# Where ten chunks of layer two's modulation are computed: all in layer one's attention, or some in its routing

## The chip, the cores and the metric

The kernel runs on one core of a Trainium2 chip. The metric is the device time of one execution in microseconds; lower is better. The kernel before takes 2189.89 us (median of 3 runs, 2189.32 to 2190.16). The profile comes from one further execution on the same core.

## The reference, cut to what matters

Two blocks of two layers each run one after the other; the change lies in the first block. Its layer takes 256 latent tokens `xl` and 256 context tokens `xc` of width 1024 and, for each of the two streams, six modulation vectors of width 1024:

```python
sh1, sc1, g1, sh2, sc2, g2 = split(silu(c) @ ada_w + ada_b)        # latent; ada_w is 1024 x 6144, one per layer
csh1, csc1, cg1, csh2, csc2, cg2 = split(silu(c_ctx) @ ada_w + ada_b)
hl = rmsnorm(xl, norm1_g) * (1 + sc1) + sh1
...
a_l = mla_latent(...)   # 6 heads over 512 keys (context and latent)
b_l = swa_latent(...)   # 6 heads over 512 keys, windowed, with a sink
cv_l = short_conv(...)
xl = xl + g1 * (concat([a_l, b_l, cv_l]) @ w_o)
xl = xl + g2 * ec_ffn(rmsnorm(xl, norm2_g) * (1 + sc2) + sh2, ...)
# layer one alone also does the same for xc: 12 heads over its own 256 keys, and its own experts
```

`ec_ffn` takes a softmax over 16 experts for each token, lets each expert choose its 32 best tokens of each stream, and runs gate, up and down matrices (1024 x 512, 1024 x 512, 512 x 1024) on them. `c` and `c_ctx` don't depend on the layers, so layer two's modulation can be computed at any time before layer two uses it. All is in float32.

## The kernel before, in words

Activations lie with the channels on the 128 partitions. Weights come in chunks of 2 MB (1024 x 512) through one ordered list, `stream` (lines 385 to 431). SyncE issues their loads in the order `load_order` (lines 433 to 438, 3084 to 3118), each when the chunk that held its slot before has been read by TensorE. There are three slots in `ring` and one in `cst`; a new chunk takes the one whose chunk is oldest in the list. A few experts' matrices have slots of their own: the first expert's down matrix (`STORE_SLOT`) and the second's gate matrix (`GATHER_SLOT`) go into parts of `arena` that are free from the end of layer one's attention on. `load_order` puts these two ahead of the modulation chunks 8 and 9 of layer two.

A modulation chunk i of layer l is 512 of the 6144 columns of `ada_w`. `rows_tensor` (line 612) multiplies it with the two conditions as eight products in four column groups, into rows of bank 7, which `take` keeps for this. The chunks are gathered in groups, for layer two (0 to 5), (6 to 9), (10, 11). After a group's last chunk, `rows_scalar` copies the bank out, `ada_tensor` turns the rows into columns with four products, and `ada_vector` adds the bias. While bank 7 is in use, `take` rotates over seven banks instead of eight (`rotating`).

In layer one's attention (`hybrid_tensor`, line 1074) the 12 latent and the 12 context heads run in one loop, `attend_tensor` (line 874). A step i of it on TensorE is: the scores of head i+1; what `between` (here `ada`, line 1134) puts there; in odd steps the products with the values of heads i-3 and i-2; the turning of head i-1's probabilities. VectorE's order in a step (`attend_vector`) is: maxima of head i, normalisation of head i-1, copy of half of head i-2's turned probabilities, then its part of `ada`. ScalarE takes the exponentials and the other half. Heads 0 to 11 have 512 keys, 12 to 23 have 256. `ADA_AT` says at which heads a chunk stands: for layer two's chunks 0 to 5 these are 12, 14, ..., 22; layer two's own attention has chunks 10 and 11 at heads 3 and 7.

After the attention come the output products with `w_o` (two chunks), then the routing in `moe_tensor` (line 1576). There TensorE makes the router's logits, turns tokens (`htok`), turns the affinities (`affT`), and VectorE selects the 32 best tokens of each expert and numbers them (`pos`, lines 1668 to 1675); the positions are turned (`posT`), and from them the selection matrices and 16 gather products (`gather_tensor`) are made; then the experts begin. Chunks 6 to 9 of layer two stand in this routing: 6 before the affinities are turned, 7 to 9 before the positions are, the column product after the gather. Layer two's routing has no chunks; `keep_busy(5)` (line 315) puts ten products there whose result nobody reads. `keep_busy(pe, n)` is 2n products of 128 x 128 with 256 columns.

Of the kernel before, what the change touches and what calls it, by code (L numbers as in the profile page):

```python
# [29 lines left out]
NE, CAP, FF = 16, 32, 512  # L30
# [175 lines left out]
def program(nc, A, out, book):  # L206
    ctx = ExitStack()
    with ctx:
# [78 lines left out]
        turn, rotating = [0], [7]  # L287
# [27 lines left out]
        def keep_busy(pe, n):  # L315

            b = take(pe, "idle", turn[0])
            for _ in range(2 * n):
                mm(b[:, 0:2 * P], ones, cst[:, 0:2 * P], 0, 1)
            holder[(turn[0] - 1) % rotating[0]] = None  # L320
# [52 lines left out]
        ADA_FIRST = 4  # L373
        ADA_LATE = 12
        ADA_GROUPS = ((0, ADA_FIRST, ADA_LATE), (0, 6, 10, ADA_LATE))
        ADA_AT = ((12, 14, 16, 18, 20, 22), (3, 7))

        def ada_slot(l, i):

# [9 lines left out]
        def ada_chunk(l, i):  # L389
            w_chunk(A["ada_w"][l, :, i * 512:(i + 1) * 512], KD, 512)  # L390
# [4 lines left out]
        for l in range(L):  # L395
            for c, (a, b) in enumerate(IN1):
                w_chunk(A["w_in"][l, :, a:b], KD, b - a)
                for i in ada_after(l, c):
                    ada_chunk(0, i)
            for i in range(6) if l == 0 else range(10, ADA_LATE):  # L400
                ada_chunk(1, i)
            for i in range(2):
                w_chunk(A["w_o"][l, :, i * 512:(i + 1) * 512], KD, 512)
            for i in range(6, 10) if l == 0 else ():
                ada_chunk(1, i)
            for e in range(NE):
                run_chunk(l, e, "gate", A["exp_w_gate"][l, e], KD, FF)
                run_chunk(l, e, "up", A["exp_w_up"][l, e], KD, FF)
                stream.append((A["exp_w_down"][l, e].rearrange("(h p b) n -> p h b n", h=2, b=2), FF // P, D))
                settle(homes_of(l, e, "down"))  # L410
            last_expert.append(len(stream) - 1)
# [19 lines left out]
                settle([*range(RING), DOWN_SLOT])  # L431

        load_order = list(range(len(stream)))
        experts_at = last_expert[0] - 3 * NE + 1
        early = [experts_at + 2, experts_at + 3]
        load_order[experts_at - 2:experts_at + 4] = early + [experts_at + i for i in (-2, -1, 0, 1)]
        first = last_expert[L - 1] - 3 * NE + 1
        load_order[first:first + 13] = [first + i for i in (0, 1, 7, 8, 2, 4, 5, 6, 9, 10, 3, 12, 11)]

# [172 lines left out]
        def rows_tensor(pe, l, i):  # L612
            first, n = ada_group(l, i)
            w, r = next_weights(pe), i - first
            if r == 0:
                take(pe, "mods_rows", l, first)
            o = COND_AT - 2 * r
            for k in range(KD):
                g = 32 * (k % 4)
                last = PE.matmul(banks[7][g:g + 32, :], cond32[:, k, o:o + 32], w[:, k, :], start=(r == 0 and k < 4), stop=(r == n - 1 and k >= 4))  # L620
            last.then_inc(*tensor.mark("mods_rows", l, i))
            chunk_read()
# [10 lines left out]
        def ada_tensor(pe, l, i):  # L633
            first, n = ada_group(l, i)
            if i < first + n - 1:
                return
            pe.wait_ge(*scalar.at("mods_rows", l, first))
            b = take(pe, "mods", l, first)
            for m in range(4):
                last = mm(b[:, 2 * n * m:2 * n * (m + 1)], group_rows(l, first)[:, m * P:(m + 1) * P], C("pick")[:, 0:2 * n], 0, 1)  # L640
            last.then_inc(*tensor.mark("mods", l, first))
# [934 lines left out]
        def moe_tensor(pe, l):  # L1576
            NS = 2 if l < L - 1 else 1
            T = NS * S
            routed = take(pe, "router", l)

            def route(s, ks):

                sl = slice(s * S, (s + 1) * S)
                for k in ks:
                    pe.wait_ge(*vector.at("raw", ("n2", l, s), k))
                    g = 32 * (k % 4)
                    last = PE.matmul(routed[g:g + 32, sl], wide_rtr[:, l, k, :], gained(l, s, k), start=k < 4, stop=k >= 4)
                return last

            for s in range(NS - 1):  # L1590
                route(s, range(KD))
            route(NS - 1, range(KD - 1))
            route(NS - 1, (KD - 1,)).then_inc(*tensor.mark("router", l))
            token_mean_tensor(pe, l, NS - 1)
            tokens_left = [2 * j + half for half in range(2) for j in range(2 * NS - 2, 2 * NS)]
            htok_tensor(pe, l, tokens_left[0])
            pe.wait_ge(*vector.at("router", l))
            b = take(pe, "logits", l)
            for j in range(2):
                for s in range(NS):  # L1600
                    o = 32 * j + 16 * s
                    last = mm(b[:, o:o + NE], logits[:, s * S + j * P:s * S + (j + 1) * P], C("pick")[:, 0:NE], 0, 1)
            last.then_inc(*tensor.mark("logits", l))
            for i in tokens_left[1:]:
                htok_tensor(pe, l, i)
            if NS == 2:
                rotating[0] = 7
                rows_tensor(pe, 1, 6)
            pe.wait_ge(*vector.at("aff", l))
            b = take(pe, "affT", l)  # L1610
            for j in range(2):
                last = PE.transpose(b[0:32, j * P:(j + 1) * P], aff[:, j].rearrange("p s e -> p (s e)"), ident)
            last.then_inc(*tensor.mark("affT", l))
            if NS == 2:
                for i in range(7, 10):
                    rows_tensor(pe, 1, i)
            else:
                keep_busy(pe, 5)
            pe.wait_ge(*vector.at("pos", l))
            b = take(pe, "posT", l)  # L1620
            for j in range(2):
                last = PE.transpose(b[:, j * 32:(j + 1) * 32], pos[:, j * P:(j + 1) * P], ident[0:32, 0:32])
            last.then_inc(*tensor.mark("posT", l))

            pe.wait_ge(*scalar.at("htok", l, 2 * NS - 1, 1))
            for s in range(NS):
                pe.wait_ge(*vector.at("sel", l, s, 0))
                for k in range(KD if NS == 2 else 3):
                    gather_tensor(pe, l, s, k, 0)
            if NS == 2:  # L1630
                ada_tensor(pe, 1, 9)
                rotating[0] = 8
                pe.wait_ge(*vector.at("sel", l, NS - 1, 1))
            for e in range(NE):
                expert_tensor(pe, l, e)
            pe.wait_ge(*scalar.at("expert_down", l, NE - 1))
            pe.wait_ge(*vector.at("expert_down", l, NE - 1))
            for s in range(NS):
                for d in range(KD):
                    scatter_tensor(pe, l, 3, s, d)  # L1640
            tensor.close(("moe", l))

        def moe_vector(dve, l):
            NS = 2 if l < L - 1 else 1
# [42 lines left out]
                    gather_vector(dve, l, s, k, 0)  # L1687
            dve.wait_ge(*vector.now("sel"))
            if NS == 2:
                ada_vector(dve, 1, 9)  # L1690
                shift_columns_vector(dve)
            for e in range(NE):
                expert_vector(dve, l, e)
# [9 lines left out]
        def moe_scalar(act, l):  # L1703
            NS = 2 if l < L - 1 else 1
            token_root_scalar(act, l, NS - 1)
            SC.activation(warmed, eps, ACT.Exp).then_inc(*scalar.mark("warm"))
            late_tokens = [2 * j + half for half in range(2) for j in range(2 * NS - 2, 2 * NS)]
            htok_scalar(act, l, late_tokens[0])
            a = aff[:, :, 0:NS, :]
            act.wait_ge(*vector.at("logits", l))  # L1710
            SC.activation(a, a, ACT.Exp).then_inc(*scalar.mark("aff_exp", l))
            for i in late_tokens[1:]:
                htok_scalar(act, l, i)
            act.wait_ge(*scalar.now("warm"))
            SC.activation(warmed, eps, ACT.Silu).then_inc(*scalar.mark("warm"))
            if NS == 2:
                rows_scalar(act, 1, 9)
            for s in range(NS):
                for k in range(1, KD, 2):
                    gather_scalar(act, l, s, k, 0)  # L1720
            for e in range(NE):
                expert_scalar(act, l, e)
            SC.activation(warmed, eps, ACT.Sqrt).then_inc(*scalar.mark("warm"))
            if NS == 2:
                unscaled_scalar(act)
            for d in range(KD):
                squares_scalar(act, NS * S, after_moe(l), d, vector.at("scattered", l, NS - 1, d))
            join(scalar, act, ("moe", l))
# [1434 lines left out]
```

## Time and profile before

| | us |
|---|---|
| median of the runs | 2189.89 |
| the profiled execution | 2189.6 |
| its span, first to last instruction | 2187.8 |
| TensorE busy | 2040.3 (93%) |
| VectorE busy | 922.2 (42%) |
| ScalarE busy | 451.7 (21%) |

Engines in the rows: PE is TensorE, DVE VectorE, ACT ScalarE, SP SyncE, whose DMA queue is SPq. A float32 product shows as two records. Starts are us from the span's beginning. A timeline row is: start, duration, engine, line, operation, what it writes and reads, its shape, the count of records, and in brackets the idle time before it with what ended it. The ends of TensorE's records are modelled. PEclk is the granted clock as a share of 2.4 GHz.

### The profile page before, as it was taken

How to read it: one execution, taken by the hardware profiler on the slowest of the kernel's cores; microseconds unless marked ns; L12 is line 12 of the kernel's file. 1: busy time of each engine (PE TensorE's matmuls, PEld its weight loads, DVE VectorE, ACT ScalarE, POOL GpSimd, SP SyncE). 2: the span in 40 equal slices, each digit the busy share in tenths (PEclk: the TensorE clock that was granted, in tenths of full speed). 3: DMA queues.
4: the chain of work that ended last, by engine and by line, in shares of the span. 5: the costliest groups of instructions: out<-in, count | busy, mean ns of one | idle time of the engine just before them, and what ended most of it. 6: DMA issues, size and time to landing. Idle time of an engine off the chain costs nothing.

```text
span 2187.8 us, 32669 instructions
## 1 busy us (share of the span) xinstructions
PE 2040.3 (93%) x14109; PEld 1589.6 (73%) x14109; DVE 922.2 (42%) x1888; ACT 451.7 (21%) x993; POOL 89.0 (4%) x89
## 2 busy tenths in 40 slices
PE   6999999999899997669999999999999998999998
PEld 3444586655565575447878878999987888889998
DVE  2137723232337531214454414566325543246662
ACT  3004512111223421001332112100013411210001
POOL 1000010000010000000001100000100011000000
PEclk9999999999999999889999999999999999999999
DMA  9751537999933479996333124455552331344462
GB/s 370 252 194 45 197 137 283 387 425 426 412 117 141 164 288 425 423 424 248 117 115 116 39 95 144 153 186 145 164 173 78 116 116 39 113 146 162 138 175 76
DMA packets 182145, 435.70 MB, mean 199 GB/s; under 512 B 6346, under 2 KB 72818, under 8 KB 166130
## 3 DMA queue, kind: packets, MB, share of 16 engines
q1 hardware_dynamic: 180864, 431.19, 53.4%
q8 instruction: 113, 1.85, 0.4%
q10 hardware_dynamic: 1138, 2.41, 0.3%
q14 instruction: 30, 0.25, 0.0%
HBM read 432.53 MB, written 1.05 MB: 198 GB/s over the span
## 4 chain that ended last, share of the span: by engine, by line
PE 82%; DMA 11%; DVE 4%; issue 1%; ACT 1%; ACTq 0%; DVEq 0%
PE bank L284 77%; DMA ring<-in_exp_w_up 5%; DMA ring<-in_exp_w_gate 2%; PE bank L620 2%; DMA ring<-in_exp_w_down 1%; PE bank L889 1%; DMA cst<-in_exp_w_up 1%; DMA ring<-in_w_in 1%; PE bank L1053 1%; DMA arena<-in_x 1%; DVE arena L838 0%; DVE arena L943 0%; ACT arena L843 0%; PE bank L541 0%; PE bank L1566 0%
## 5 line engine op out<-in xcount | busy, mean ns | idle before, releaser
L284 PE MATMUL bank<-h,ring 128*128 128x256 f32 (+2 forms) x3296 | 722.7, 377 | 8.6 <-DMA ring<-in_w_in 2.2
L284 PEld LDWEIGHTS bank<-h,ring 128*128 128x128 f32 x3296 | 579.5, 191 | 133.7 <-issue 60.2
L284 PE MATMUL bank<-arena 128*128 128x128 f32 (+11 forms) x3528 | 454.1, 325 | 45.4 <-DMA arena<-in_exp_w_up 11.3
L284 PEld LDWEIGHTS bank<-arena 128*128 128x128 f32 (+5 forms) x3528 | 343.6, 170 | 133.6 <-issue 53.8
L284 PE MATMUL bank<-arena,ring 128*128 128x128 f32 (+1 forms) x1704 | 267.9, 317 | 1.0 <-PE bank L284 1.0
L284 PEld LDWEIGHTS bank<-arena,ring 128*128 128x128 f32 x1704 | 245.9, 191 | 19.6 <-PE bank L284 1.8
L843 ACT ACTIVATE arena<-bank 128x256 f32<-128x256 f32 (+6 forms) x225 | 99.8, 463 | 496.9 <-PE bank L284 474.1
L284 PE MATMUL bank<-ring,arena 128*32 128x128 f32 (+1 forms) x1600 | 123.2, 355 | 28.5 <-DMA ring<-in_exp_w_up 16.5
L838 DVE COPY arena<-bank 128x512 f32<-128x512 f32 (+6 forms) x88 | 49.9, 569 | 211.1 <-PE bank L284 144.8
L284 PEld LDWEIGHTS bank<-ring,arena 128*32 128x32 f32 (+1 forms) x1600 | 86.1, 134 | 67.7 <-DMA ring<-in_exp_w_up 21.3
L687 POOL TENSOR_TENSOR arena<-arena 128x256 f32<-128x256 f32 (+1 forms) x53 | 46.5, 877 | 1437.0 <-ACT arena L674 1205.1
L284 PE MATMUL bank<-h,arena 128*128 128x128 f32 (+2 forms) x640 | 102.4, 318 | 2.6 <-ACT arena L1557 2.6
L284 PEld LDWEIGHTS bank<-h,arena 128*128 128x128 f32 (+1 forms) x640 | 80.2, 177 | 13.2 <-issue 4.8
L674 ACT ACTIVATE arena<-x 128x256 f32<-128x256 f32 (+1 forms) x80 | 34.8, 458 | 247.7 <-DVE x L2574 86.8
L2729 DVE TENSOR_TENSOR arena<-arena,bank 128x256 f32<-128x256 f32 (+1 forms) x140 | 53.3, 392 | 75.2 <-PE bank L284 74.4
L1557 ACT ACTIVATE arena<-bank 32x512 f32<-32x512 f32 (+1 forms) x64 | 30.8, 481 | 217.3 <-PE bank L284 216.9
L1545 DVE COPY arena<-bank 32x512 f32<-32x512 f32 (+1 forms) x64 | 35.7, 558 | 89.1 <-PE bank L284 88.7
L284 PE MATMUL bank<-h,cst 128*128 128x256 f32 (+1 forms) x224 | 62.8, 441 | 0.0
L843 ACT ACTIVATE h<-bank 128x256 f32<-128x256 f32 (+1 forms) x60 | 24.4, 406 | 156.9 <-PE bank L284 128.8
L284 PEld LDWEIGHTS bank<-h,cst 128*128 128x128 f32 x224 | 42.4, 190 | 19.7 <-issue 14.7
L969 ACT ACTIVATE arena<-bank,stat 128x512 f32<-128x512 f32 (+1 forms) x88 | 51.2, 587 | 8.5 <-DVE stat L931 8.5
L1538 DVE TENSOR_TENSOR rstd<-rstd,bank 128x128 f32<-128x128 f32 x16 | 4.6, 289 | 111.1 <-PE bank L284 111.1
(377 smaller groups left out, 1725.0 us busy)
## 6 DMA issues: line engine op xcount, KB each, us to landing
ring<-in_w_in SPq DMA_DIRECT2D x32, 2048.0 KB, 7.9
ring<-in_exp_w_up SPq DMA_DIRECT2D x21, 2048.0 KB, 14.9
ring<-in_ada_w SPq DMA_DIRECT2D x18, 2048.0 KB, 10.2
ring<-in_exp_w_gate SPq DMA_DIRECT2D x16, 2048.0 KB, 13.9
ring<-in_exp_w_down SPq DMA_DIRECT2D x16, 2048.0 KB, 16.0
ring<-in_w_ffn_gate SPq DMA_DIRECT2D x10, 2048.0 KB, 7.8
ring<-in_w_ffn_up SPq DMA_DIRECT2D x10, 2048.0 KB, 7.9
arena<-in_exp_w_down SPq DMA_DIRECT2D x9, 2048.0 KB, 17.5
```

What stands on the lines that cost most here:

```text
L284: return PE.matmul(o, lhsT, rhs, start=(k == 0), stop=(k == n - 1))
L620: last = PE.matmul(banks[7][g:g + 32, :], cond32[:, k, o:o + 32], w[:, k, :], start=(r == 0 and k < 4), stop=(r == n - 1 and k >= 4))
L674: SC.activation(squared(T, tag, k), x[:, k, s * S:s * S + T], ACT.Square).then_inc(*scalar.mark("squares", tag, k))
L687: nc.gpsimd.tensor_tensor(squared(T, tag, 0), squared(T, tag, 0), squared(T, tag, k), ALU.add).then_inc(*gpsimd.mark("summed", tag))
L838: V.tensor_copy(dst, src).then_inc(*vector.mark(*key))
L843: SC.activation(dst, src, func, **kw).then_inc(*scalar.mark(*key))
L889: last = PE.transpose(b[:, k * P:(k + 1) * P], prob[i % 2][:, j, k * P:(k + 1) * P], ident)
L969: SC.activation(prob[i % 2][:, j, 0:nk], bank("scores", tag, i, j)[:, 0:nk], ACT.Exp, bias=nm[:, j:j + 1], scale=scale, accum_out=sm[:, j: ...
L1053: PE.matmul(sums[i][:, 0:S], w[:, k, i * P:(i + 1) * P], unscaled[:, k, :], start=k == 0, stop=False)
L1545: last = V.tensor_copy(yst[32 * q:32 * q + 32, g % 2, s, 512:1024] if NS == 2 else yst[32 * q:32 * q + 32, g % 2, 0, 512 + 256 * s:768 + 2 ...
L1557: last = SC.activation(yst[32 * q:32 * q + 32, g % 2, s, 0:512] if NS == 2 else yst[32 * q:32 * q + 32, g % 2, 0, 256 * s:256 + 256 * s], ...
L2729: V.tensor_tensor(o, a, part_of(bank("product", l, n, p), i), ALU.add).then_inc(*vector.mark("product" if free else "partial", l, n, p))
```

## The change

Layer two's chunks 0 to 9 all stand in layer one's attention, at heads 4, 6, ..., 22. With the groups as they are, the column products come at head 15 (chunks 0 to 5) and head 23 (6 to 9). The chunks' loads come in the same order ahead of the two `w_o` chunks, and the reordering of the first experts' loads goes. The routing of layer one has dummies in their place, `keep_busy(2)` before the affinities are turned and `keep_busy(5)` before the positions are, and rotates over eight banks.

```diff
-        ADA_AT = ((12, 14, 16, 18, 20, 22), (3, 7))
+        ADA_AT = ((4, 6, 8, 10, 12, 14, 16, 18, 20, 22), (3, 7))
...
-            for i in range(6) if l == 0 else range(10, ADA_LATE):
+            for i in range(10) if l == 0 else range(10, ADA_LATE):
                 ada_chunk(1, i)
             for i in range(2):
                 w_chunk(A["w_o"][l, :, i * 512:(i + 1) * 512], KD, 512)
-            for i in range(6, 10) if l == 0 else ():
-                ada_chunk(1, i)
...
         load_order = list(range(len(stream)))
-        experts_at = last_expert[0] - 3 * NE + 1
-        early = [experts_at + 2, experts_at + 3]
-        load_order[experts_at - 2:experts_at + 4] = early + [experts_at + i for i in (-2, -1, 0, 1)]
...
             if NS == 2:
-                rotating[0] = 7
-                rows_tensor(pe, 1, 6)
+                keep_busy(pe, 2)
             pe.wait_ge(*vector.at("aff", l))
...
-            if NS == 2:
-                for i in range(7, 10):
-                    rows_tensor(pe, 1, i)
-            else:
-                keep_busy(pe, 5)
+            keep_busy(pe, 5)
             pe.wait_ge(*vector.at("pos", l))
...
             if NS == 2:
-                ada_tensor(pe, 1, 9)
-                rotating[0] = 8
                 pe.wait_ge(*vector.at("sel", l, NS - 1, 1))
...
             if NS == 2:
-                ada_vector(dve, 1, 9)
                 shift_columns_vector(dve)
...
-            if NS == 2:
-                rows_scalar(act, 1, 9)
```

## Rows read from the trace of the kernel before

**Rows 1.** The page, chain of waits: shares of the span by engine.

```profile
PE 82%; DMA 11%; DVE 4%; issue 1%; ACT 1%; ACTq 0%; DVEq 0%
```

**Rows 2.** Windows: stretch, length, busy PE, PEld, DVE, ACT, POOL; PEclk, DMA share, GB/s.

```profile
368.00:370.00 2.00, 2.00 (x22) 1.32 (x20) 0.00 (x0) 0.18 (x1) 0.00 (x0) 1.00 0.00 0
405.00:436.00 31.00, 30.75 (x221) 19.51 (x219) 8.40 (x16) 5.30 (x11) 0.00 (x0) 1.00 1.01 426
```

**Rows 3.** Waits of TensorE from 366 to 600 us: total, times, longest.

```profile
PE bank L284 <- DMA ring<-in_exp_w_up: 6.1, 5, 2.9
PE bank L284 <- DMA cst<-in_exp_w_up: 1.6, 2, 1.2
```

**Rows 4.** Timeline of TensorE, layer one's attention: products with the values, a column product.

```profile
210.00 1.95 PE L284 MATMUL bank<-arena 128*64 128x256 f32 x16 [0.27 <-DVE arena L838]
...
218.00 1.95 PE L284 MATMUL bank<-arena 128*64 128x256 f32 x16 [0.19 <-DVE arena L838]
...
226.01 1.95 PE L284 MATMUL bank<-arena 128*64 128x256 f32 x16 [0.19 <-DVE arena L838]
...
234.01 1.95 PE L284 MATMUL bank<-arena 128*64 128x256 f32 x16 [1.23 <-DVE arena L838]
...
271.83 1.06 PE L284 MATMUL bank<-cst,arena 128*128 128x12 f32 x8
```

**Rows 5.** Timeline of TensorE, layer two's attention, a chunk (L620) at head 7.

```profile
717.36 1.95 PE L284 MATMUL bank<-arena 128*64 128x256 f32 x16 [0.27 <-DVE arena L838]
...
725.10 1.92 PE L620 MATMUL bank<-cst,arena 128*32 128x512 f32 x16
726.95 1.95 PE L284 MATMUL bank<-arena 128*64 128x256 f32 x16
...
736.74 1.95 PE L284 MATMUL bank<-arena 128*64 128x256 f32 x16 [1.07 <-DVE arena L838]
```

**Rows 6.** Timeline of TensorE, layer one's routing, to the column product.

```profile
342.22 1.92 PE L620 MATMUL bank<-ring,arena 128*32 128x512 f32 x16
344.08 0.40 PE L1612 MATMUL bank<-cst,stat 128*32 128x128 f32 x2
...
349.86 0.31 PE L1622 MATMUL bank<-cst,rstd 32*128 32x32 f32 x2
351.33 7.58 PE L284 MATMUL bank<-arena 128*128 128x256 f32 x34 [1.16 <-issue]
...
365.22 0.95 PE L284 MATMUL bank<-cst,late 128*128 128x8 f32 x8
```

**Rows 7.** Timeline of VectorE there, first and last of the selection.

```profile
344.51 0.42 DVE L1670 MAX8 stat<-bank 32x8 f32<-32x256 f32 x1 [1.42 <-PE bank L1612]
...
349.39 0.41 DVE L1675 TENSOR_TENSOR rstd<-rstd 32x256 f32<-32x256 f32 x1
```

**Rows 8.** Timeline of TensorE, layer two's routing: dummies, positions turned, gather.

```profile
786.68 4.48 PE L284 MATMUL bank<-cst 128*128 128x256 f32 x20
792.22 0.31 PE L1622 MATMUL bank<-cst,rstd 32*128 32x32 f32 x2 [1.06 <-DVE rstd L1675]
793.42 3.04 PE L284 MATMUL bank<-arena 128*128 128x128 f32 x16 [0.89 <-issue]
```

**Rows 9.** Window in that gather, columns as in rows 2.

```profile
795.00:796.00 1.00, 1.00 (x6) 1.00 (x6) 0.35 (x1) 0.16 (x1) 0.00 (x0) 0.50 0.05 16
```

**Rows 10.** Timeline of TensorE, work after waits: two experts' up, products with the values.

```profile
554.88 5.36 PE L284 MATMUL bank<-ring,arena 128*64 128x256 f32 x32 [2.91 <-DMA ring<-in_exp_w_up]
...
584.23 3.67 PE L284 MATMUL bank<-ring,arena 128*64 128x256 f32 x32 [1.21 <-DMA ring<-in_exp_w_up]
...
744.74 1.95 PE L284 MATMUL bank<-arena 128*64 128x256 f32 x16 [2.10 <-DVE arena L838]
```

**Rows 11.** Timeline of SyncE's DMA queue, the third expert's gate matrix.

```profile
369.82 0.33 SPq L3086 DMA_DIRECT2D ring<-in_exp_w_gate  x1
```

## The prediction

> **What bounds the kernel now.** The page's chain of waits comes first: TensorE holds 82% of it and DMA 11% [rows 1]. So a microsecond of TensorE work is worth a microsecond wherever no other engine ends last, and the DMA share has to be placed. The windows and the waits of TensorE place it: from 405 to 436 us the DMA engines are 1.01 busy, and from 366 to 600 us, the experts of layer one, TensorE waits 6.1 + 1.6 us for two of the weight groups [rows 2, 3]. The change lies ahead of that, in the first attention (202 to 277 us) and the first routing (337 to 366 us). The timeline of TensorE there is the third view. In the attention, a pair of heads takes 8.01 us (218.00 to 226.01), and TensorE's only waits are those in front of the products with the values: 0.27, 0.19, 0.19 and 1.23 us, all put down to VectorE's copy of the turned probabilities [rows 4]. So both engines are nearly full there; the reader is to see that there is little room for more TensorE work. In the routing TensorE has no wait until the probabilities' positions are done, then 1.16 us [rows 6].
>
> **The change, part by part.** Times are set against the profiled execution, 2189.6 us (span 2187.8 and 1.8 around it); the median of the runs is 2189.89, so a forecast for one serves for the other within 0.3 us.
>
> *Four row chunks more in the attention.* `ADA_AT` now gives chunks 0 to 3 to heads 4, 6, 8 and 10, and 4 to 9 to heads 12 to 22, which had six chunks already. So heads 12 to 22 keep their TensorE work, and four times one chunk is added to the earlier heads. One chunk is 16 records and holds TensorE from 342.22 to 344.08, 1.86 us [rows 6]. What of it is hidden is the wait in front of the values. The best row for it lies in layer two, whose first heads are the same and where one chunk sits at head 7 (725.10): the pair of heads from 717.36 to 726.95 takes 9.59 us, against 8.01 for the same pair in layer one [rows 4, 5]. That is +1.58 a chunk. In layer two the chunk is put before the values, here (even heads) before the turning; I followed VectorE's order by hand: its copy for the values then ends about 1.1 us before TensorE gets there, so TensorE bounds the pair in both places. Three chunks (heads 4, 6, 8): 3 x 1.58 = 4.74. The fourth, at head 10, falls into the pair with the 1.23 us wait, where the keys become half as long: 1.86 - 1.23 = 0.63. Sum +5.4 us. Bounds: nothing hidden, 4 x 1.86 = 7.4; all hidden, 0. I take 5.4, since layer two's row is the same work.
>
> *The products that turn rows into columns.* Before, one stands at the attention's end (1.06 us) and one at the end of the routing's gather (0.95 us) [rows 4, 6]. After, both stand in the attention, at heads 15 and 23. So +0.95 there and -0.95 in the routing: 0. A cost may hide in it: VectorE waits for the product before it goes on to the next scores, and behind it stand that head's maximum and normalisation, for which TensorE's next turning waits. In layer two, where such a product stands at head 8, the next wait is 1.07 instead of 0.19 us [rows 4, 5], so 0.88 lost. At head 15 the keys are half as long and the next head has a chunk in front of its turning, which gives VectorE 1.86 us to catch up. So I take 0, and keep 0.9 as the bound; no reason is seen for a gain.
>
> *The routing.* Four chunks leave it and dummies come. The first chunk (1.86 us) becomes 4 products, 8 records. Layer two's routing has the longer dummy, 20 records in 4.48 us [rows 8], so 8 take 1.8: -0.1 us until the affinities are turned. The other three chunks end at 349.86, where the positions are turned; VectorE's selection, from 344.51 to 349.39 + 0.41 = 349.80, ends there too [rows 6, 7], so that path stays whole and the dummy of 4.5 us ends 1 us before it. Sum -0.1 us; at most -0.2.
>
> *The clock.* After the change TensorE has an idle us before the positions are turned and then the 1.16 us before the gather, where before only the latter stood [rows 6]. Layer two's routing has just that shape: dummies to 791.2, waits of 1.06 and 0.89 us with 0.31 us of work between, and the granted clock is 0.50 in 795 to 796, the 1.2 GHz level [rows 8, 9]. What a fall costs is read at 554.88, where after a wait of 2.91 us 32 records took 5.36 us, and at 584.23, where the same took 3.67 [rows 10]: 1.7 us. Against it: the 2.10 us wait at 744.74 was followed by 16 records in the full-clock time of 1.95 [rows 10], as at 218.00. The gather after the routing is bound by TensorE, so a fall counts in full. Bounds 0 and 1.7; I take 1.7, since layer two's routing is the nearest row. The Trainium skill, "TensorE: Matmul & The Clock Gate" (HAM oscillation), warns that waits between bursts of matmuls let the array fall to half rate, so that each following burst starts slow. By that rule the sum would be +7.0, and by the row at 744.74 alone +5.3. The two falls in the trace agree with it, the wait at 744.74 does not.
>
> *The loads.* The four ring slots that held chunks 6 to 9 during the routing are free earlier, so the first two experts' weights are loaded before the routing and not in it; two loads out of order lose their special place but still wait for the end of the attention. From the third expert on nothing moves: its gate matrix goes into the slot that the first expert's gate matrix leaves, and is issued when TensorE has read that (369.82) [rows 11]. The DMA engines are at 0.00 in 368 to 370 [rows 2], so no backlog of the routing's loads reaches into this. So the DMA-bound stage starts from the same event, has the same work, and moves by as much as TensorE comes late. 0 us; the bound below is the loss of all DMA waits, in the rivals. The chunks for heads 4 to 10 lie in their slots before the attention, as those for heads 12 to 18 do now; SyncE's queue meets the attention's end, which releases the first expert's down matrix, in the same place of its order or later, and nothing behind it is needed before the routing.
>
> *Banks.* The attention takes one bank more, the routing one more in sum, and in the routing eight rotate instead of seven. A take waits for what it held seven or eight takes ago, which has been read by then. 0; bounds by the smallest and largest waits for VectorE among the rows, 0.2 and 1.2 us at one place, of either sign.
>
> Sum: 5.4 + 0 - 0.1 + 1.7 = +7.0, so 2196.6 us; 2194.9 without the clock's fall.
>
> **The rivals.**
>
> *The clock holds* (28%). The dummies do their work, the two short waits don't pull the clock down: 2189.6 + 5.3 = 2194.9. For: the 2.10 us at 744.74. Against: the like-built routing of layer two.
>
> *The loads run ahead* (7%), the case on the other side. If having the two experts' weights in SBUF earlier lets the stream get ahead of TensorE, the DMA waits go, 6.1 + 1.6 us, and with them the clock's fall at 555, 1.7. That is -9.4 + 5.3 = -4.1 (and less if the clock falls in the routing): 2185.5. It decides once the third expert's first load is issued before TensorE has read the first expert's gate. The Trainium skill, "DMA: Bandwidth & Descriptors" (Rules for kernel authors), speaks for it: issue a DMA early and wait late. For it in the trace: DMA is full from 405 on, so any load finished sooner would count. Against: the slot rule above, with the idle DMA at 368 to 370.
>
> *The chunks are hidden* (10%). TensorE's ends are modelled, so its real idle time in the first heads could be larger than 0.2 us a pair, and most of the four chunks fit: between 2189.5 and 2193. Against: layer two's pair of 9.59 us.
>
> *Everything is paid* (5%). No wait covers a chunk, the product at head 15 delays VectorE as in layer two: 7.4 + 0.9 - 0.1 + 1.7 = +9.9, 2199.5.
>
> **How the numbers follow.** The forecast has 50%, the rivals 28, 7, 10 and 5. The predicted time is that of the forecast, 2196.6. The range 2193.0 to 2199.0 holds the forecast, the holding clock with the banks' 1.2 us, and part of the last; it leaves out the hidden chunks and the loads ahead, 17%, and a little of the last. No change that a measurement can tell is 0.2%, 4.4 us. Slower: 50 + 25 (of the 28; its lower edge lies within 4.4 us) + 5 = 80%. Same: 3 + 10 + 2 (of the 7) = 15%. Faster: 5%.
>
> **What would show it.** In the profile after: pairs of heads from 202 to 226 of some 9.6 us with no wait before the values, and head 12's scores some 5.4 us later; the end of the attention 6.3 us later; from there to the gather's end 1 us less, or about the same with a granted clock near 0.50 in its first 3 us; the third expert's gate matrix issued when the first one's is read; TensorE's waits for the experts' loads near 8 us as before. The prediction is wrong if the pairs stay at 8 us, if these waits vanish, or if the experts take longer or shorter by more than a microsecond.

## The result, and the profile after

The changed kernel takes 2192.68 us (median of 13 runs, 2190.81 to 2196.51), the kernel before 2188.26 on the same chip (13 runs, 2183.32 to 2190.16). The ratio is 1.0025, with a 95% interval of 1.0017 to 1.0033: 5.5 us slower, between 3.7 and 7.2 (the medians alone differ by 4.4). The forecast of +7.0 us lies inside, near the upper end. As an absolute time 2192.68 is 3.9 us below the forecast of 2196.6 and 0.3 below its range, 2193.0 to 2199.0; 1.6 us of that is the kernel before, which here takes 2188.26 and not 2189.89. Set against the kernel before, the range is +3.1 to +9.1, and +5.5 lies in it. The profiled execution took 2193.0 us, its span is 2191.2.

The first view of the profile after is TensorE's timeline in layer one's attention; line numbers of the changed kernel are five or more lower (L615 is `rows_tensor`).

```profile
216.73 1.93 PE L615 MATMUL bank<-ring,arena 128*32 128x512 f32 x16
218.58 1.09 PE L884 MATMUL bank<-cst,arena 128*128 128x128 f32 x8
219.61 3.86 PE L284 MATMUL bank<-arena 64*128 64x512 f32 x20
223.40 1.09 PE L884 MATMUL bank<-cst,arena 128*128 128x128 f32 x8
224.42 1.98 PE L284 MATMUL bank<-arena 64*128 64x512 f32 x4
226.33 1.92 PE L615 MATMUL bank<-ring,arena 128*32 128x512 f32 x16
...
235.93 1.92 PE L615 MATMUL bank<-cst,arena 128*32 128x512 f32 x16
...
250.68 1.92 PE L615 MATMUL bank<-ring,arena 128*32 128x512 f32 x16
...
253.89 0.96 PE L284 MATMUL bank<-cst,arena 128*128 128x12 f32 x8
...
257.17 0.70 PE L284 MATMUL bank<-arena 96*128 96x256 f32 x2 [0.28 <-ACT arena L964]
257.80 1.92 PE L615 MATMUL bank<-ring,arena 128*32 128x512 f32 x16
```

From chunk to chunk a pair of heads takes 9.60 us, and the products with the values follow the scores with no wait: they are in one group of 20 records at 219.61, where [rows 4] had 0.19 us of idle time in front of them. After the new column product at 253.89 a small wait for ScalarE appears at 257.17.

The same view in the routing, and a window in its gather (columns as in [rows 2]):

```profile
349.12 1.89 PE L284 MATMUL bank<-cst 128*128 128x256 f32 x8
350.85 0.38 PE L1606 MATMUL bank<-cst,stat 128*32 128x128 f32 x2
351.07 4.48 PE L284 MATMUL bank<-cst 128*128 128x256 f32 x20
356.62 0.31 PE L1612 MATMUL bank<-cst,rstd 32*128 32x32 f32 x2 [1.07 <-DVE rstd L1663]
358.08 9.02 PE L284 MATMUL bank<-arena 128*128 128x256 f32 x34 [1.16 <-issue]
```

```profile
359.00:360.00 1.00, 1.00 (x4) 0.75 (x3) 0.99 (x3) 0.00 (x0) 0.00 (x0) 0.50 0.00 0
```

The dummies end, TensorE waits 1.07 and 1.16 us, and the gather's first 34 records take 9.02 us instead of 7.58 [rows 6], with a granted clock of 0.50, the 1.2 GHz level. Below, such a stretch is called a fall of the clock. Of the experts that follow, the waits and the load that the prediction named:

```profile
PE bank L284 <- DMA ring<-in_exp_w_up: 6.0, 5, 1.8
PE bank L284 <- DMA cst<-in_exp_w_up: 1.6, 2, 1.2
```

```profile
377.22 0.33 SPq L3071 DMA_DIRECT2D ring<-in_exp_w_gate  x1
```

The waits are those of [rows 3] in sum (6.0 for 6.1, and 1.6), and the third expert's gate matrix is issued 7.4 us later than in [rows 11], as late as TensorE is.

For the comparison of all runs the profiles are cut into stages by starts on TensorE's timeline. In the kernel before these are 195.01 (first turning of probabilities in layer one's attention), 277.19 (first output product), 351.33 (gather), 366.10 (first expert), 595.62 (layer two's first product), 702.23 (first turning in layer two's attention), 751.93 (its first output product) and 998.09 (after its experts); the last stage goes to the span's end. The 106.6 us from layer two's first product to its attention are the same in all profiles and left out; the column "attention and rest of layer two" contains "attention two". Lengths in us:

| | attention one | to the gather | gather | experts one | attention two | attention and rest of layer two | block two |
|---|---|---|---|---|---|---|---|
| before | 82.18 | 74.14 | 14.77 | 229.52 | 49.70 | 295.86 | 1189.7 |
| before, again | 82.15 | 74.14 | 14.77 | 228.73 | 53.00 | 296.61 | 1189.9 |
| after | 89.05 | 73.76 | 15.42 | 228.41 | 52.95 | 295.76 | 1186.9 |
| after, again | 89.05 | 73.76 | 13.98 | 228.78 | 51.37 | 296.56 | 1186.9 |
| no products | 83.61 | 73.76 | 15.67 | 228.94 | 51.21 | 295.65 | 1188.5 |
| fuller dummies | 89.05 | 73.76 | 13.99 | 229.37 | 52.95 | 296.08 | 1191.5 |
| late loads | 89.07 | 73.76 | 13.98 | 228.77 | 52.95 | 296.36 | 1190.3 |
| pure delay | 89.16 | 73.92 | 14.78 | 228.53 | 52.96 | 295.97 | 1190.0 |
| chunks in waits | 80.78 | 74.26 | 13.99 | 228.51 | 47.16 | 291.30 | 1189.7 |
| waits and dummies | 80.78 | 74.25 | 13.99 | 228.86 | 47.15 | 292.14 | 1188.4 |

### The profile page after: what moved, and what is told of

Read it like the earlier page. It is cut to its first block, busy times and chain, and to the rows that moved or that the text cites. A ratio compares the mean times of both kernels' runs of the same rounds, so it can differ in the third digit from the quotient of the medians.

```text
span 2191.2 us, 32725 instructions
## 1 busy us (share of the span) xinstructions
PE 2045.6 (93%) x14137; PEld 1590.4 (73%) x14137; DVE 922.4 (42%) x1888; ACT 450.8 (21%) x993; POOL 88.9 (4%) x89
## 3 DMA queue, kind: packets, MB, share of 16 engines
q8 instruction: 113, 1.85, 0.4%
## 4 chain that ended last, share of the span: by engine, by line
PE 83%; DMA 10%; DVE 4%; ACT 1%; issue 1%; ACTq 0%; DVEq 0%
PE bank L284 78%; DMA ring<-in_exp_w_up 4%; DMA ring<-in_exp_w_gate 2%; PE bank L615 2%; DMA ring<-in_exp_w_down 1%; DMA cst<-in_exp_w_up 1%; PE bank L884 1%; DMA ring<-in_w_in 1%; PE bank L1048 1%; DMA arena<-in_x 1%; ACT arena L838 0%; DVE arena L833 0%; DVE arena L938 0%; PE bank L536 0%; PE bank L1561 0%
## 5 line engine op out<-in xcount | busy, mean ns | idle before, releaser
L284 PE MATMUL bank<-arena 128*128 128x128 f32 (+11 forms) x3528 | 449.4, 320 | 40.1 <-DMA arena<-in_exp_w_gate 7.9
L284 PEld LDWEIGHTS bank<-arena 128*128 128x128 f32 (+5 forms) x3528 | 337.7, 167 | 128.4 <-issue 56.0
L284 PE MATMUL bank<-cst,arena 128*64 128x256 f32 (+6 forms) x472 | 42.3, 364 | 11.2 <-DMA cst<-in_exp_w_gate 5.8
```

Source lines behind the costliest of these rows:

```text
L284: return PE.matmul(o, lhsT, rhs, start=(k == 0), stop=(k == n - 1))
```

## The experiments

The theory: the change costs what the four chunks take from TensorE in the first twelve heads beyond the waits that they fill, plus a fall of the clock in the routing; all after it, the DMA-bound experts too, moves by as much. The rivals: the loads, now earlier, pay back or cost something; the routing is the cause; the falls of the clock alone make the difference.

**The four chunks without their products.** In the changed kernel:

```diff
-            for k in range(KD):
-                g = 32 * (k % 4)
-                last = PE.matmul(banks[7][g:g + 32, :], cond32[:, k, o:o + 32], w[:, k, :], start=(r == 0 and k < 4), stop=(r == n - 1 and k >= 4))
+            if l == 1 and i < 4:
+                last = PE.matmul(banks[7][0:32, 0:64], cond32[:, 0, o:o + 32], w[:, 0, 0:64], start=True, stop=True)
+            else:
+                first_of = 4 if (l, first) == (1, 0) else 0
+                for k in range(KD):
+                    g = 32 * (k % 4)
+                    last = PE.matmul(banks[7][g:g + 32, :], cond32[:, k, o:o + 32], w[:, k, :], start=(r == first_of and k < 4), stop=(r == n - 1 and k >= 4))
```

> The changed kernel, in which the chunks 0 to 3 (heads 4, 6, 8 and 10) keep their loads and their waits but have one product of 64 columns each instead of eight of 512; their part of layer two's modulation is left out. Theory: the pairs of heads fall back from 9.6 to 8.0 us and the attention is 5.3 us shorter than in the changed kernel; the experts after it move by the same 5.3 us, so the time is 5.3 us below the changed kernel and within 2.5 us of the kernel before (one column product and the clock's fall in the routing stay). Rival, the change's time comes from the loads or from the routing: the time stays 4 to 6 us above the kernel before.

Measured: 2188.82 us (11 runs), ratio to the kernel before 1.0001 (0.9992 to 1.0010). The attention is 5.44 us shorter than after (83.61 for 89.05). TensorE's timeline in this kernel (L614 is `rows_tensor`):

```profile
214.08 0.30 PE L614 MATMUL bank<-ring,arena 128*32 128x64 f32 x2
...
222.08 0.30 PE L614 MATMUL bank<-ring,arena 128*32 128x64 f32 x2
...
230.08 0.30 PE L614 MATMUL bank<-cst,arena 128*32 128x64 f32 x2
...
233.28 1.95 PE L284 MATMUL bank<-arena 128*64 128x256 f32 x16 [1.00 <-DVE arena L837]
```

The pair of heads is back at 8.00 us and the wait before the values at 233.28 is back. So these products are the cost: with their loads in the new order and the dummies in place the time is that of the kernel before, within 2.2 us. The rival, 4 to 6 us above it, is out. This profile has the fall in the gather too (15.67), so that fall alone doesn't bring the changed kernel's time either.

**Fuller dummies in the routing.** In the changed kernel:

```diff
-            keep_busy(pe, 5)
+            keep_busy(pe, 6 if NS == 2 else 5)
             pe.wait_ge(*vector.at("pos", l))
...
             last.then_inc(*tensor.mark("posT", l))
+            if NS == 2:
+                keep_busy(pe, 1)
```

> The changed kernel with more dummies in layer one's routing: 12 products instead of 10 before the positions are turned, and two between that and the gather, so that both waits are filled. Theory: the granted clock stays at 1.00 in the gather, which takes 13.9 us from its first to the first expert's first product as in the kernel before, instead of 15.4, and all after it comes 1.5 us earlier than in the changed kernel; in the time this is 1.5 us less, if later falls of the clock stay as many. Rival, the fall does not come from these waits: the granted clock falls to 0.50 within 5 us of the gather's start all the same.

Measured: 2192.95 us (9 runs), ratio 1.0029 (1.0019 to 1.0038): not less than the changed kernel's 1.0025. The routing's timeline:

```profile
350.79 5.35 PE L284 MATMUL bank<-cst 128*128 128x256 f32 x24
356.34 0.31 PE L1612 MATMUL bank<-cst,rstd 32*128 32x32 f32 x2 [0.20 <-DVE rstd L1665]
356.57 1.13 PE L284 MATMUL bank<-cst 128*128 128x256 f32 x4
357.80 7.58 PE L284 MATMUL bank<-arena 128*128 128x256 f32 x34
```

The waits are filled, the 34 records take 7.58 us, the gather 13.99: the profile did what the theory said. But two other profiles, of the changed kernel again and of the late loads, show gathers of 13.98 with both waits in place, so this one alone doesn't show that the dummies kept the clock up, and the expected 1.5 us is not seen in the time. Inconclusive.

**Late loads.** In the changed kernel:

```diff
+        experts_at = last_expert[0] - 3 * NE + 1
+        load_order[experts_at:experts_at + 4] = [experts_at + i for i in (2, 3, 0, 1)]
...
+                    if n == experts_at:
+                        sp.wait_ge(*tensor.at("router", 0))
```

> The changed kernel with the first expert's gate and up matrices and the second's up and down held back until the router's logits of layer one are done, as late as the kernel before loads them; nothing else differs. Theory: those loads were early for nothing, the third expert's gate matrix is issued at the same time as in the changed kernel (377 us) and the time is the same within 1 us. Rival, loads that run ahead pay back part of the attention's cost: the waits for the experts' loads grow by 3 us or more, and the time by as much.

Measured: 2194.55 us (6 runs), ratio 1.0030 (1.0018 to 1.0042), beside 1.0025. SyncE's DMA queue and TensorE's gather:

```profile
344.50 0.35 SPq L3073 DMA_DIRECT2D ring<-in_exp_w_gate  x1
344.90 0.90 SPq L3073 DMA_DIRECT2D ring<-in_exp_w_up  x2
345.85 0.53 SPq L3073 DMA_DIRECT2D cst<-in_exp_w_down  x1
374.52 0.33 SPq L3073 DMA_DIRECT2D ring<-in_exp_w_gate  x1
```

```profile
355.36 0.31 PE L1614 MATMUL bank<-cst,rstd 32*128 32x32 f32 x2 [1.07 <-DVE rstd L1665]
356.83 7.58 PE L284 MATMUL bank<-arena 128*128 128x256 f32 x34 [1.16 <-issue]
```

In the changed kernel these four loads are issued at 272.09, 278.25, 330.00 and 343.81 us, so the first expert's two come 72 and 67 us later here, the second's 15 and 2. The third expert's gate matrix is still issued 3.7 us after the first expert's products begin (370.81), as after (377.22 - 373.50). The experts take 228.77 us; the second profile of the changed kernel has 228.78. So the early loads neither help nor harm in the experts' stage. The expectation of the same time within 1 us can't be told from this with intervals of 2 us; the expected 377 us for that load was missed by 2.7, since TensorE reached this routing 1.3 us earlier and its gather had no fall of the clock, with the same waits in front of it.

**A pure delay in the kernel before.**

```diff
             join(tensor, pe, ("heads_done", l))
             rotating[0] = 8
+            if l == 0:
+                keep_busy(pe, 8)
```

> The kernel before with 16 dummy products of TensorE (32 records, 6.9 us) between layer one's attention and its output products, and nothing else. Theory: whatever makes TensorE late there moves all after it by as much, the DMA-bound experts too, so the time is 6.9 us above the kernel before, give or take falls of the clock that come or go further on (1.6 us each). Rival, the experts' stage or another one makes up for lateness: 0 to 4 us.

Measured: 2192.98 us (7 runs), ratio 1.0026 (1.0015 to 1.0037), that is 3.3 to 8.1 us. The profile shows the dummies as one group in front of the output products:

```profile
276.25 7.14 PE L284 MATMUL bank<-cst 128*128 128x256 f32 x32 [0.57 <-ACT h L843]
283.23 7.07 PE L284 MATMUL bank<-h,ring 128*128 128x256 f32 x32
```

The attention's stage is 6.98 us longer, and from its start to layer two's first product it is 406.39 us, against 400.61 and 399.79 in the two profiles of the kernel before: 5.8 or 6.6 us. So lateness at this place stays; what is left over, 0.4 to 1.2 us, is as large as the two profiles of the kernel before differ in the experts' stage (229.52 and 228.73). A delay of 6.98 us with no loads moved and no chunk added in the attention gives the changed kernel's time within the intervals.

**The changed kernel and the kernel before, again.** No edit.

> The changed kernel once more, for one profile. Theory: the falls of TensorE's clock (each some 1.6 us of lost work) are a matter of chance from run to run, so the stages without a fall take what they took in the first profile to 0.1 us (attention 89.05 us), while the gather after the routing takes 15.4 us with a fall or 14.0 without, and block two differs by one or more steps of 1.6 us. Rival: the falls belong to the kernel and come at the same places (357, 743, 753, 1852 and 1862 us).

> The kernel before once more, for one profile. Theory as for the changed kernel: attention 82.2 us as in the first profile, layer two's attention 49.7 us plus 1.6 us for each fall of the clock there, block two 1189.7 us plus or minus steps of 1.6 us. Rival: the same places as in the first profile (555, 794, 852, 1220, 1234, 1808, 1859 us).

Measured: 2192.29 and 2189.54 us. The stages without a fall repeat to 0.03 us (attention, routing). The falls ahead of block two, in the gather and in layer two's attention, don't keep their places. The second profile of the changed kernel has the waits of the first and no fall after them:

```profile
356.22 0.31 PE L1612 MATMUL bank<-cst,rstd 32*128 32x32 f32 x2 [1.07 <-DVE rstd L1663]
357.68 7.58 PE L284 MATMUL bank<-arena 128*128 128x256 f32 x34 [1.16 <-issue]
```

and the second of the kernel before has two where the first [rows 5, 10] had none, after the same waits in layer two's attention:

```profile
735.82 3.62 PE L284 MATMUL bank<-arena 128*64 128x256 f32 x16 [1.07 <-DVE arena L838]
...
745.49 3.16 PE L284 MATMUL bank<-arena 128*64 128x256 f32 x16 [2.09 <-DVE arena L838]
```

16 records take 3.62 and 3.16 us there instead of 1.95. So these falls do change from run to run, and the rival, the same places each time, is out for these stages; what decides between them is not shown. For block two neither theory nor rival fits whole: both kernels repeated their lengths (1186.9 twice, 1189.7 and 1189.9), though the kernel before had its falls there at 1220, 1234, 1808 and 1859 us the first time and at 1220, 1264, 1275 and 1821 the second, and the changed kernel only at 1852 and 1862 both times.

**Chunks where TensorE waits.** In the kernel before:

```diff
-        ADA_AT = ((12, 14, 16, 18, 20, 22), (3, 7))
+        ADA_AT = ((3, 10, 16, 18, 20, 22), (3, 11))
...
             last.then_inc(*tensor.mark("posT", l))
+            if NS == 2:
+                ada_tensor(pe, 1, 9)
...
             if NS == 2:
-                ada_tensor(pe, 1, 9)
                 rotating[0] = 8
...
+            if NS == 2:
+                ada_vector(dve, 1, 9)
             for s in range(NS):
                 for k in range(0, KD, 2):
                     gather_vector(dve, l, s, k, 0)
             dve.wait_ge(*vector.now("sel"))
             if NS == 2:
-                ada_vector(dve, 1, 9)
                 shift_columns_vector(dve)
```

> The kernel before with its chunks put where TensorE waits: layer two's chunks 0 to 5 at heads 3, 10, 16, 18, 20, 22 instead of 12 to 22, chunks 6 to 9 still in the routing, their column product ahead of the gather instead of behind it, and in layer two's attention the chunk of head 7 at head 11. Theory, what a chunk costs is 1.86 us less the wait that it fills: head 3 costs 0.2 (wait of 1.65), head 10 0.6, the two taken from heads 12 and 14 give 0.9 each (VectorE bounds those pairs then), the product gives 0.8: layer one's attention and gather are together 1.8 us shorter than before. Layer two's attention 2.5 us shorter, 47.2 us without a fall of the clock. In all -4.3 us, 2183.5 for 2187.8. Rival, the waits are not real room, and a chunk costs 1.86 us anywhere: attention of layer one no shorter than 82 us, and no gain beyond 1 us.

Measured: 2177.93 us (5 runs, 2177.14 to 2181.74) for 2188.59, ratio 0.9957 (0.9945 to 0.9970): 9.4 us less. The wait at head 3 in the kernel before, of 1.65 us, is in no row so far:

```profile
202.25 1.95 PE L284 MATMUL bank<-arena 128*64 128x256 f32 x16 [1.65 <-DVE arena L838]
```

The timeline with the chunks moved, in layer one's attention, the routing and layer two's attention:

```profile
200.29 1.92 PE L620 MATMUL bank<-ring,arena 128*32 128x512 f32 x16
202.15 1.95 PE L284 MATMUL bank<-arena 128*64 128x256 f32 x16
...
230.71 1.92 PE L620 MATMUL bank<-ring,arena 128*32 128x512 f32 x16
...
348.90 1.06 PE L284 MATMUL bank<-cst,late 128*128 128x8 f32 x8 [0.37 <-ACT late L631]
349.81 7.58 PE L284 MATMUL bank<-arena 128*128 128x256 f32 x34
...
735.87 1.92 PE L620 MATMUL bank<-cst,arena 128*32 128x512 f32 x16
738.04 1.95 PE L284 MATMUL bank<-arena 128*64 128x256 f32 x16 [0.25 <-DVE arena L838]
```

The chunk at head 3 leaves no wait at 202.15; from the attention's start (194.77 here, 195.01 before) to these products it is 7.38 us for 7.24, so the chunk costs 0.14. The column product sits in the wait before the gather, which had been 1.16 us [rows 6]. In layer two the chunk at head 11 leaves 0.25 us of the wait of 2.10 [rows 10]. Layer one's attention and gather are 1.40 + 0.78 us shorter, 0.12 is lost on the way to the gather, and layer two's attention is 2.54 shorter than the one without a fall: 4.6, with 4.3 expected. That a chunk costs its length less the wait which it fills holds. The time gained more, and for part of that the table shows where. With the old places layer two's attention takes 49.70 us without a fall (one profile), 51.2 to 51.4 with one (two profiles) and 52.95 to 53.00 with two (five profiles); this profile and the next have none there, and 47.15. So against the usual profile some 5.8 us are gained in this stage and not 2.54. The other runs show more of it: the mean granted clock is 0.985 in these five runs and 0.982 in the nine of the kernel before beside them, which makes some 6 us less of full clock lost over the whole kernel, an estimate from the two means (1.5% of 2178 us against 1.8% of 2188). How much of that shows in the time is not known. The profiled run is one of the slower two (2181.71 us, clock 0.981); the three near 2177 us have 0.985 to 0.987.

**The same with fuller dummies in layer two's routing.**

```diff
-                keep_busy(pe, 5)
+                keep_busy(pe, 6)
             pe.wait_ge(*vector.at("pos", l))
...
             if NS == 2:
                 ada_tensor(pe, 1, 9)
+            else:
+                keep_busy(pe, 1)
```

> As the kernel with the chunks put in waits, and layer two's routing has 12 dummy products instead of 10 and two more ahead of its gather, so that its waits of 1.06 and 0.89 us are filled. Theory: no fall of the clock within 10 us of that gather; up to 1.6 us less than the kernel with the chunks in the waits, where that one has such a fall, and the same where it has none. Rival: a fall comes there all the same, or the dummies delay the positions' turning: 0 to 1 us more.

Measured: 2180.69 us (5 runs), ratio 0.9965 (0.9951 to 0.9978); beside 0.9957 it is no gain. The waits are filled, and no fall comes there, but neither did one in the kernel with the chunks in the waits. Inconclusive as to the dummies.

```profile
785.83 0.30 PE L1622 MATMUL bank<-cst,rstd 32*128 32x32 f32 x2 [0.20 <-DVE rstd L1678]
```

## Why the prediction was right, and where its sizes were off

**The chunks.** Predicted +5.4 us (three times 1.58, once 0.63). The pairs became 9.60 us, as layer two's pair [rows 5] said. Taking the products away gave back 5.44. Right, in mechanism and size. These are distances between starts, not modelled ends, so the rival of hidden chunks is out; so is the one in which everything is paid, since a pair takes 9.60 us and not 8.01 + 1.86. One reading was short: TensorE's waits in this attention are not only the four named, there is the one of 1.65 us at 202.25 too. It stands ahead of head 4, no added chunk fills it, and the sum is not touched; but it was the best place for a chunk.

**The column products.** Predicted 0 in sum, +0.95 and -0.95, with a bound of 0.9 for what hides. The attention as a whole became 6.87 us longer where 6.3 was expected, and without the four chunks 1.43 longer: some 0.5 more than the product, a wait for ScalarE of 0.28 among it. The place is the product at head 15: the chunks on both sides of it start 7.12 us apart (250.68 and 257.80), where in the kernel before it was 5.77:

```profile
244.94 1.92 PE L620 MATMUL bank<-ring,arena 128*32 128x512 f32 x16
...
250.71 1.92 PE L620 MATMUL bank<-ring,arena 128*32 128x512 f32 x16
```

The gather without a fall is 0.79 shorter, not 0.95. So this term was +0.6, within its bound; the bank that the attention takes more, predicted at 0, is not told apart from it.

**The routing.** Predicted -0.1, measured -0.38: the affinities are turned 6.77 us later than before, where the output products begin 7.13 later. Of this 0.13 is the exchange of the chunk for dummies, as predicted (1.73 us from 349.12 to 350.85, for 1.86); the dummies also start 1.34 us after the last tokens' turning begins (347.78 to 349.12), where the chunk started 1.58 after it (340.64 to 342.22). A small miss, of the other sign than that of the column products.

**The clock.** This is the step whose size was wrong: 1.7 us were added as a sure cost. In the first profile the fall came just there and cost 1.44 us of gather (15.42 against 13.98), since part of the slow stretch fell into the wait in front of it (the granted clock is 0.50 from 357.6 to 358, and the gather starts at 358.08); in the profile without products it cost 1.69. But of four profiles with these two waits, two show the fall (after, no products) and two don't (after again, late loads). Its mean, 0.8 us, is about half of the term. In the three profiles with the second wait alone (both of the kernel before, the pure delay) there is none, so the added wait may well matter, but these are few profiles. The rival in which the clock holds, at +5.3, is thus no worse than the forecast, and the timed +5.5 lies nearer to it. The rule of the Trainium skill that the prediction weighed ("TensorE: Matmul & The Clock Gate", HAM oscillation: waits between bursts let the clock fall) is drawn there from a kernel with longer waits than these. The two profiles with the fall after waits of 1.07 and 1.16 us agree with it, the two without don't.

**The loads.** Predicted 0. The late loads and the issue times bear it out. The rival of loads that run ahead is out: the waits of TensorE for these matrices stayed at 6.0 + 1.6 us. By one of its own signs, experts longer or shorter by more than 1 us, the prediction fails by a hair in the first pair of profiles (229.52 and 228.41); but the kernel before alone differs by 0.79 between its two profiles, and 228.73 against 228.78 in the second pair shows no change.

**The rest.** Predicted to move as one piece; the pure delay shows that it does, within about 1 us. Of the terms as measured, +6.87 - 0.38 - 0.79 is +5.7 us without a fall and +7.1 with one. The timed +5.5 (3.7 to 7.2) fits either.

In the first pair of profiles the spans differ by only 3.4 us, which would have read as half the effect lost. Against the +7.1 us of the stages 2.8 us are missing in block two, which the change doesn't touch, and 1.1 in the experts of layer one, little more than the kernel before differs from itself there. In block two of the kernel before there are two falls after waits of 1.85 and 1.83 us (with a window in the first of them), and in the changed kernel the same waits without:

```profile
1220.02 1.33 PE L284 MATMUL bank<-h,x 64*128 64x128 f32 x16 [1.85 <-DVE x L2000]
1221.28 5.26 PE L284 MATMUL bank<-arena 128*128 128x128 f32 x32
...
1233.55 5.47 PE L284 MATMUL bank<-arena 128*128 128x128 f32 x32 [1.83 <-ACT arena L843]
```

```profile
1221.00:1222.00 1.00, 1.00 (x7) 0.78 (x6) 1.00 (x3) 0.26 (x1) 0.09 (x1) 0.50 0.00 0
```

The changed kernel:

```profile
1226.21 1.16 PE L284 MATMUL bank<-h,x 64*128 64x128 f32 x16 [1.85 <-DVE x L1985]
1227.30 3.84 PE L284 MATMUL bank<-arena 128*128 128x128 f32 x32
...
1238.15 3.84 PE L284 MATMUL bank<-arena 128*128 128x128 f32 x32 [1.83 <-ACT arena L838]
```

Over all ten profiles block two's length goes with the count of its falls, with the same code in each: 1186.9 us with two (both of the changed kernel), 1188.4 and 1188.5 with three, 1189.7 to 1191.5 with four. When the block begins doesn't decide it: the fuller dummies begin it at 1003.86 us and have four falls, between the changed kernel's two profiles, at 1003.61 and 1004.28, with two each. So the 2.8 us need not follow from the change, though both profiles of each kernel repeated their length; what decides is left open.

## What to carry to other kernels

Before work is moved off a stage, look for the waits of the engine that gets it: a chunk of 1.86 us cost 1.6 where 0.2 us was idle and 0.14 where 1.65 us was. The three chunks that stood behind the turning of the affinities cost nothing: from there to the turning of the positions it is 5.78 us with them (344.08 to 349.86) and 5.77 with dummies that leave 1.07 us idle (350.85 to 356.62). Look for the same code elsewhere in the trace: layer two's attention already showed the pair of heads with a chunk in it. And compare profiles stage by stage before explaining a difference of spans: a few steps of 1.6 us, from falls of the clock far from the change, can hide or double an effect of 5 us.

## What the runs showed of the hardware that was not expected

The same wait in the same kernel is followed by a fall of TensorE's clock in one run and not in the next (after waits of 1.07 and 1.16 us: 34 records in 9.02 or 7.58 us), and each fall lengthens its stage by some 1.5 us: block two takes 1186.9 us with two of them, 1188.4 to 1188.5 with three and 1189.7 to 1191.5 with four. The changed kernel's times spread over 5.7 us in 13 runs; over 23 runs of the kernel before the spread goes with the mean granted clock, 2183.82 us at 0.988 and 2189.34 and 2190.29 at 0.979 and 0.980. And filling waits gained more than the waits: with the chunks moved into them 9.4 us (between 6.6 and 12.0) were gained where 4.3 were worked out from the waits alone. In part this is that no fall came in layer two's attention, where seven of the eight profiles with the old places have one or two; by the mean clock of the runs, 0.985 for 0.982, there were fewer falls in the rest of the kernel too, but which ones no profile shows.
